# One gather slot of a mixture-of-experts kernel given up for one more resident weight piece

**Profile.** One profiled execution on the slowest core, in us unless ns is written; L12 is line 12 of the kernel. 1 busy time (PEld: TensorE's weight loads), 2 busy tenths in 40 slices (PEclk: granted clock), 3 DMA queues, 4 the chain that ended last, 5 costly groups with the idle time before them and its releaser, 6 DMA issues.

```text
span 3179.3 us, 39057 instructions
## 1 busy us (share of the span) xinstructions
PE 2338.0 (74%) x13224; PEld 937.6 (29%) x13224; DVE 2213.3 (70%) x5651; ACT 1294.0 (41%) x3719; POOL 1216.7 (38%) x1076
## 2 busy tenths in 40 slices
PE   6997768576876777885695796956686667866766
PEld 2345225122341235431251251511142112511111
DVE  2314876966578657769858868599949996794444
ACT  3223454345534454533433534343344434443333
POOL 1101333344434343335433434345434554344432
PEclk9998889788887899887796797967698767966676
DMA  8787999999999999999999999999999999999998
GB/s 322 266 315 311 421 377 420 421 398 418 420 420 414 421 410 420 409 420 421 419 415 412 398 420 421 415 390 408 421 420 420 400 421 421 417 379 422 421 421 355
DMA packets 178552, 1275.07 MB, mean 401 GB/s; under 512 B 20528, under 2 KB 21424, under 8 KB 24752
## 3 DMA queue, kind: packets, MB, share of 16 engines
q0 software_dynamic: 154368, 1124.14, 86.3%
q1 hardware_dynamic: 23984, 148.44, 11.5%
HBM read 1270.41 MB, written 2.10 MB: 400 GB/s over the span
## 4 chain that ended last, share of the span: by engine, by line
DMA 32%; PE 31%; DVE 22%; issue 8%; ACT 7%; POOL 1%; DVEq 0%; SPq 0%; ACTq 0%; POOLq 0%
DMA ring<-in_experts,expert 30%; PE psum L1872 10%; DVE ring L1556 8%; PE psum L1625 7%; PE psum L1643 4%; PE psum L1816 3%; DVE arena L1446 2%; PE psum L1606 1%; DMA weights<-in_chunks 1%; PE psum L1592 1%; PE psum L1660 1%; DVE arena L1474 1%; ACT shares_of L1181 1%; ACT diag L1182 1%; PE psum L1598 1%
## 5 line engine op out<-in xcount | busy, mean ns | idle before, releaser
L1872 PE MATMUL psum<-ring,diag 64*64 64x512 f32 x8192 | 1386.6, 782 | 718.6 <-ACT diag L1182 714.7
L903 POOL DMA_INDIRECT ring<-in_experts,expert x1024 | 1191.0, 1163 | 1735.4 <-PE psum L1872 1593.2
L1556 DVE CUSTOM_DVE_ANT_0 ring<-ring,h 128x1024 f32<-128x1024 f32 x1024 | 1228.6, 1223 | 465.0 <-DMA ring<-in_experts,expert 444.7
L1180 ACT ACTIVATE acts<-dots 128x1 f32<-128x1 f32 x1024 | 206.2, 201 | 1400.6 <-DVE dots L1556 1386.6
L1872 PEld LDWEIGHTS psum<-ring,diag 64*64 64x64 f32 x8192 | 279.9, 158 | 1651.2 <-ACT diag L1182 1476.6
L1182 ACT ACTIVATE diag<-ident_half,shares_of 128x64 f32<-128x64 f32 x1024 | 356.2, 348 | 33.4
L1181 ACT ACTIVATE shares_of<-acts,gate 128x1 f32<-128x1 f32 x1024 | 301.5, 294 | 33.2
L1446 DVE SCALAR_TENSOR_TENSOR arena<-kept,rope_cos,arena 128x128 f32<-128x128 f32 x960 | 262.6, 346 | 0.1
L1643 PEld LDWEIGHTS psum<-arena,weights 128*128 128x128 f32 x2048 | 235.1, 193 | 49.4 <-issue 34.1
L1643 PE MATMUL psum<-arena,weights 128*128 128x128 f32 x2048 | 246.2, 279 | 3.7 <-DMA weights<-in_chunks 3.7
L929 ACT ACTIVATE arena<-psum 128x512 f32<-128x512 f32 (+2 forms) x121 | 81.7, 676 | 223.3 <-PE psum L1643 135.8
(11 more groups left out here) (165 smaller groups left out, 1572.8 us busy)
## 6 DMA issues: line engine op xcount, KB each, us to landing
weights<-in_chunks SPq DMA_DIRECT2D x128, 1024.0 KB, 9.8
ring<-in_chunks POOLq DMA_DIRECT2D x46, 1024.0 KB, 7.6
ring<-in_experts,expert POOLq DMA_INDIRECT x1024, 16.5
arena<-in_chunks SPq DMA_DIRECT2D x10, 512.0 KB, 10.8
x<-in_x SPq DMA_DIRECT2D x1, 2048.0 KB, 19.2
kept<-in_chunks POOLq DMA_DIRECT2D x2, 1024.0 KB, 19.3
out_x<-x SPq DMA_DIRECT2D x4, 512.0 KB, 11.9
arena<-in_vn_gain SPq DMA_DIRECT2D x3, 512.0 KB, 13.1
```

Of the source, the lines that this page charges most:

```text
L903: pool.indirect_dma_start(out=ring[:, k, :], out_offset=None, in_=table, in_offset=bass.IndirectOffsetOnAxis(ap=expert[:, s.b % 2, n:n + 1 ...
L1180: step(act.activation(acts[:, k:k + 1], dots[:, k:k + 1], ACT.Gelu))
L1556: dve.tensor_tensor_reduce(out=ring[:, k, 0:D], in0=ring[:, k, 0:D], in1=h2[:, s.b % 2, :], scale=1.0, scalar=0.0, op0=ALU.mult, op1=ALU.a ...
L1872: pe.matmul(ffn_out[rows_out, r * COLS:(r + 1) * COLS], diag[rows_in, k, :], ring[rows_in, k, D + n * COLS:D + (n + 1) * COLS], start=Fals ...
```

**Old kernel.**

| What | Before |
|---|---|
| Time, median of 3 runs | 3179.64 us (3179.37 to 3188.17) |
| Profiled execution: its time, its span | 3181.48 us, 3179.3 us |
| TensorE, VectorE busy, share of the span | 74%, 70% |
| ScalarE, GpSimd busy, share of the span | 41%, 38% |
| Moved by DMA | 1275.07 MB, mean 401 GB/s |
| Gather queue (q0), share of the DMA engines' time | 86.3% |
| Mean granted TensorE clock | 0.814 |

**Computes.**

```python
def peer_ffn(h, wq, keys, w_down, w_up):
    def block(xb):                                   # 128 tokens
        q = (xb @ wq).reshape(n, 8, 2, 128)          # the expert query: wq is 1024 x 2048
        s = jnp.einsum('nhpd,hpkd->nhpk', q, keys)
        v1, i1 = lax.top_k(s[:, :, 0], 16)
        v2, i2 = lax.top_k(s[:, :, 1], 16)
        ...                                          # the 16 best of the 256 sums, idx and gate g
        act = gelu(einsum('nhkd,nd->nhk', w_down[idx], xb))
        return einsum('nhk,nhkd->nd', g * act, w_up[idx])
    return lax.map(block, hb)                        # 4 blocks of tokens
```

**Change tried.** The ring has eight slots instead of nine. A third piece of the query weights, the second half of the third quarter, gets a buffer of its own and is loaded for the first block of each layer only. Three small temporaries of the first block, which lay in the last ring slot, move into other buffers.

```diff
@@ -48,12 +48,13 @@
 TOPK = 16
 SLOTS_PER_BLOCK = PH * TOPK
 QUARTERS = 4
+STAYING = [(3, 0), (3, 1), (2, 1)]
 PIECES = [(0, 2), (2, 4), (4, 6), (6, 8)]
 FIRST_PIECES = [(0, 1), (1, 2), (2, 4), (4, 6), (6, 8)]
 N_EXPERTS = N_KEYS * N_KEYS
 LOW = -3.0e38
 
-RING = 9
+RING = 8
 LOOK = 2
 HALF = P // 2
 FREED = 4
@@ -119,7 +120,7 @@
 
     DUOS = 3
     BUFS = 3
-    STAY = 2
+    STAY = 3
     FIRST = 8
     SIDE = (8, 0, 1, 2, 3)
 
@@ -395,12 +396,13 @@
             1.4 if hi - lo == 1 else 2.5 for lo, hi in (FIRST_PIECES if first else PIECES) for _ in range(5)))
         s.pieces = FIRST_PIECES if first else PIECES
         s.ht = self.so_far("ht_ready")
-        s.chunks = [self.pieces(WQ_CH[layer] + q) for q in range(QUARTERS - 1)]
+        s.chunks = [self.pieces(WQ_CH[layer] + q) for q in range(QUARTERS)]
         if b == 0:
-            self.staying = self.pieces(WQ_CH[layer] + QUARTERS - 1)
-            for h, c in enumerate(self.staying):
-                c.stays = h
-        s.chunks.append(self.staying)
+            self.staying = {at: s.chunks[at[0]][at[1]] for at in STAYING}
+            for n, at in enumerate(STAYING):
+                self.staying[at].stays = n
+        for q, h in STAYING:
+            s.chunks[q][h] = self.staying[q, h]
         s.q, s.s = [self.tile() for _ in range(QUARTERS)], [self.tile() for _ in range(QUARTERS)]
         s.keys, new = [], []
         for half in range(2):
@@ -417,11 +419,10 @@
         for phase, (what, q, part) in enumerate(s.work):
             if what == "linear" and part == 0:
                 s.claim(phase, s.q[q])
-                if q < QUARTERS - 1:
-                    s.read(s.chunks[q][0], phase, phase)
-                    s.read(s.chunks[q][1], phase + 1, phase + 1, s.q[q], 0)
-                else:
-                    for h, c in enumerate(s.chunks[q]):
+                for h, c in enumerate(s.chunks[q]):
+                    if (q, h) not in STAYING:
+                        s.read(c, phase + h, phase + h, *((s.q[q], 0) if h else ()))
+                    else:
                         if b == 0:
                             s.needs.setdefault(phase + h, []).append(c)
                         c.last_use = (s.q[q], 0)
@@ -711,8 +712,8 @@
         front_h = [at(t * D, D) for t in range(NT)]
 
         cond_slide = at(7680, KD * 62).rearrange("p (k n) -> p k n", k=KD)
-        first_u, first_vn = store[:, 16384:16896], store[:, 16896:17408]
-        first_gain = store[:, 17408:18432].rearrange("p (a n) -> p a n", a=2)
+        first_u, first_vn = h2[:, 0, 0:COLS], h2[:, 0, COLS:D]
+        first_gain = weights[:, Plan.BUFS + Plan.STAY - 1, 0:D].rearrange("p (a n) -> p a n", a=2)
         vn_gain = at(0, 1024).rearrange("p (a n) -> p a n", a=2)
         side_bank = [side_a, side_b, side_a]
         lines = [h2[:, 1, 0:COLS], h2[:, 1, COLS:D], h2[:, 1, 0:COLS]]
@@ -1838,7 +1839,7 @@
                 for what, q, part in s.work:
                     if what == "linear":
                         if part == 0:
-                            work = linear_t(s.q[q], 0, h_t, s.chunks[q], q < QUARTERS - 1)
+                            work = linear_t(s.q[q], 0, h_t, s.chunks[q], (q, 0) not in STAYING)
                         next(work, None)
                     elif what == "scores":
                         keys = s.keys[q // 2]
```

**After the run.** New time over old: 1.0043, so close to no change.

| | Before | After |
|---|---|---|
| Median of 6 runs each | 3180.07 us | 3195.32 us |
| Spread | 3179.37 to 3188.17 us | 3190.30 to 3198.75 us |
| Profiled execution, its time | 3181.48 us | 3198.75 us |
| Moved by DMA | 1275.07 MB | 1268.78 MB |

The ratio after / before is 1.0043 (95% interval 1.0032 to 1.0054), 10 to 17 us. The forecast was 3190 us in a range of 3168 to 3208.

A forecast was written before the change was run, and what follows sets the result against it. The prediction took the kernel to be bound by DMA from about 320 us on. It summed 3180 - 15 (bytes saved) + 22 (deeper drains) + 3 (new stalls) = 3190 us, with 3168 to 3208 us in 8 of 10 cases.

The forecast's parts named there:

- The kernel is bound by DMA: From about 320 us on, nearly every slice moves 410 to 421 GB/s, so time is bytes at that rate plus DMA idling.
- a shallower ring costs nothing in steady flow: Gather ring: a ninth gather in flight buys no rate as long as slots come back; size 0 us.
- The 16.1 us of the prediction: Gathers: median time from issue to landing, against 5.2 us at the least; the difference was read as queueing.
- Six loads of 1,024 KB: Query weights: one piece no longer loaded for three blocks of each of two layers, 2.5 us each, saving about 15 us.
- deeper drains: About nine slices under 412 GB/s, mostly where blocks meet: each drain begins one gather (2.5 us) earlier, adding 22 us.
- new ones: Gather ring: stalls that nine slots just covered may add some 3 us with eight.
- Drains come where the other engines hold slots for long: Gather queue: runs dry when other engines hold slots long enough, as at 2130 us (334 GB/s) and 2835 us (336 GB/s).
- The rival: Block ends or late expert lists set drains whatever the slots: 3165 us; faster by over 0.3% was given 0.24.

**Why the prediction was right, and where its sum was only right in total.**

**The main cause.** The kernel is slower because the ninth gather slot was worth more than the weight traffic that was bought with it. With the slot taken away alone the kernel took 3207.15 us against 3181.3 us, 25.9 us more; with the six loads left out alone it took 3170.18 us, 11.1 us less. Together that is +14.8 us, and the change measured +15.3 us (3195.32 against 3180.07 us). The slot's price is DMA time left idle: with the slot taken away alone and the bytes unchanged, the shortfall against 421 GB/s (the time in which the missing bytes would have moved at that rate) rose by 17.2 us in an execution that was 17.9 us longer.

**The kernel is bound by DMA, and a shallower ring costs nothing in steady flow: right.** The prediction read 421 GB/s as the ceiling and queueing as the reason why a gather takes 16 us to land. In the changed kernel the quiet windows still move 421 GB/s and the median gather lands 2.7 us earlier, 13.8 us after its issue instead of 16.5. (The 16.1 us of the prediction were over all that lands in the ring, with the weight pieces at the start; that does not enter its sum.) The Trainium skill (HBM Reference, Specifications (TRN2)) says that a core which streams alone measures about 425 GB/s, bounded by its 16 DMA engines; the trace agrees, with 420 to 423 GB/s in its undisturbed windows, through gathers and weight loads together.

**Six loads of 1,024 KB are worth 15 us: right in kind, a little large.** With the loads alone left out, 11.1 us came back (7 to 15). The shortfall was 6.7 us larger in that kernel than before, so a part of the freed DMA time stayed unused. Perhaps, when other engines hold the slots, fewer bytes in front of the DMA engines only let them stand idle sooner; no run tests that.

**The missing slot costs 22 us in deeper drains and 3 us in new ones: the total came out by luck, the split was wrong.** Measured were 25.9 us against 25. The forecast let each of nine slices of 80 us that fell behind before lose the time of one more gather, 2.5 us. With the slot taken away alone these nine lost 7.5 us more, 0.8 us each, and all other slices 9.7 us; in the changed kernel it was 13.0 and 17.1 us. Around the hand-overs between blocks (some 100 us at each), where two thirds of the old shortfall lay, the slot alone raised it only from 31.5 to 34.3 us; everywhere else from 16.1 to 30.5 us. So the deeper drains were put some three times too high, and the stalls that nine slots had just covered, at 3 us, some three times too low. Those near misses cannot be counted in the rate of the kernel before: in one stretch TensorE gave slots back only every 4.7 us, and the kernel moved 421 GB/s with nine slots and 355 with eight.

**Drains come where the other engines hold slots for long: right, but it is not VectorE alone.** With 130 us of VectorE's selection work left out, the shortfall around the hand-overs fell from 31.5 to 8.2 us with nine slots, so that work made most of those drains. Eight slots then cost 7.5 us (3178.61 against 3171.10 us) instead of 25.9 us, so the price of the slot hangs on the rest of the schedule. That it fell because VectorE was no longer late is not shown: most of the price had lain away from the hand-overs, and there the lighter kernel fell short by 27.3 us with nine slots already, against 16.1 us with the full selection. And in the stretch just named it was TensorE that held the slots, with VectorE busy for 2.69 of 15 us.

**The rival, that the end of a block drains the queue whatever the number of slots: wrong as to the whole, nearly right at the hand-overs.** It would have made the kernel 15 us faster. With the slot alone taken away the kernel slowed by 25.9 us; but around the hand-overs the shortfall hardly depended on the slot (31.5 and 34.3 us). What the rival left out are the stalls elsewhere.

**What stays open.** The lighter selection brought nine slots only 10 us, and of its remaining shortfall of 35.5 us 27.3 lie away from the hand-overs. In windows that hold 10.6 us of the 35.5 TensorE is busy for 14 of 15 us or more, in others that hold 7.9 us VectorE is, and in the rest neither. Why these drains grew when VectorE had less to do, and which order of work would avoid them, was not tried. Each of these splits rests on one profiled execution of each kernel. Nor was it tried whether with a lighter selection the third resident piece would pay: from +7.5 and -11.1 us one would guess so, but the 11.1 us were measured with the full selection.

**What to carry to other kernels.**

Where a DMA-bound kernel gives buffers in flight up for less traffic, price both sides in DMA time, and each by itself: the traffic was worth 11.1 us of the 15 that its bytes take at the full rate, and the buffer 25.9 us. The drains that the kernel already has do not tell the buffer's price, since here more than half of the added idle time lay where the kernel with the deeper ring had hardly fallen short. Look instead for stretches in which an engine gives buffers back more slowly than transfers land (here one in 4.7 us against one in 2.5 us) for about as long as the queue lasts, and look at every engine that stands in the way of a buffer, not only at the busiest. The price can change with the rest of the schedule: with a lighter selection the same buffer was worth 7.5 us.

**What was not expected of the hardware.**

A queue shorter by one gather did not lower the full rate: 421 GB/s in the quiet stretch with eight slots against 423, with the median gather 13.8 us from issue to landing instead of 16.5. And taking 130 us of work from VectorE gave back only 10 us: most of the drains at the hand-overs went, and others elsewhere grew, at 352 and 356 GB/s with VectorE busy for 9 and 12 of 15 us, and at 378 GB/s with TensorE busy all the time.
